# Modulation products in four 32-column strips of the array, with partial sums added by one more product

**Trace summary.** The page is one execution under the profiler, slowest core; times in us unless marked ns, Lnnn a source line. Parts: engine busy times, 40 slices in busy tenths (PEclk is TensorE's granted clock), DMA queues, the critical chain, the costliest instruction groups (busy, mean ns, idle before and its releaser), DMA issues. The chain is left out here.

```text
span 2972.5 us, 25924 instructions
## 1 busy us (share of the span) xinstructions
PE 2301.2 (77%) x6880; PEld 1198.6 (40%) x6880; DVE 1663.3 (56%) x4027; ACT 889.1 (30%) x2675; POOL 968.9 (33%) x772
## 2 busy tenths in 40 slices
PE   6876595898678696978878777978865967877776
PEld 3635352464325362533323233546653622222222
DVE  1654568646685666677435444454446695554555
ACT  1110133434433333333323323222101343333333
POOL 0000233332253334333323333310002335747764
PEclk8887797998789898988999998989977989999999
DMA  6463597997689998989999998962335979999997
GB/s 229 142 198 121 224 411 300 372 400 304 263 345 368 350 390 358 382 334 383 411 386 410 413 382 351 412 236 85 113 106 200 402 302 390 420 395 420 420 421 329
DMA packets 240961, 957.18 MB, mean 322 GB/s; under 512 B 17208, under 2 KB 136120, under 8 KB 141888
## 3 DMA queue, kind: packets, MB, share of 16 engines
q0 software_dynamic: 110592, 805.36, 66.6%
q1 hardware_dynamic: 130256, 150.49, 15.1%
HBM read 954.63 MB, written 1.15 MB: 322 GB/s over the span
## 5 line engine op out<-in xcount | busy, mean ns | idle before, releaser
L755 PE MATMUL expert_sum<-ring,diag 128*128 128x512 f32 x3072 | 1463.2, 623 | 433.5 <-ACT diag L941 432.1
L613 POOL DMA_INDIRECT ring<-in_uv,rows_idx x768 | 968.7, 1261 | 1974.5 <-PE expert_sum L755 849.9
L1339 DVE CUSTOM_DVE_ANT_0 ring<-ring,h 128x1024 f32<-128x1024 f32 x768 | 924.3, 1223 | 766.1 <-DMA ring<-in_uv,rows_idx 762.1
L755 PEld LDWEIGHTS expert_sum<-ring,diag 128*128 128x128 f32 x3072 | 576.6, 197 | 1291.8 <-issue 655.6
L933 ACT ACTIVATE gel<-dots 128x1 f32<-128x1 f32 x768 | 153.7, 200 | 1087.5 <-DVE dots L1339 1087.1
L941 ACT ACTIVATE diag<-con,wexp 128x128 f32<-128x128 f32 x768 | 308.4, 402 | 25.1
L637 PE MATMUL bank<-ht,w 128*128 128x256 f32 x1216 | 273.4, 385 | 5.1 <-ACT ht L846 3.2
L637 PEld LDWEIGHTS bank<-ht,w 128*128 128x128 f32 x1216 | 233.8, 193 | 46.8 <-issue 15.5
L936 ACT ACTIVATE wexp<-gel,gates 128x1 f32<-128x1 f32 x768 | 226.1, 294 | 39.7
L637 PE MATMUL bank<-w,ht 128*128 128x256 f32 x960 | 214.3, 385 | 2.5 <-ACT ht L910 1.5
L637 PE MATMUL bank<-w,cvec 128*2 128x256 f32 x768 | 177.0, 390 | 41.2 <-DMA w<-in_w_mod 41.2
(11 more groups left out here) (148 smaller groups left out, 1185.3 us busy)
## 6 DMA issues: line engine op xcount, KB each, us to landing
w<-in_w_mod SPq DMA_DIRECT2D x48, 1024.0 KB, 10.1
w<-in_w_q SPq DMA_DIRECT2D x24, 1024.0 KB, 6.6
w<-in_ml_w_in SPq DMA_DIRECT2D x18, 1024.0 KB, 6.0
w<-in_ab_w_in SPq DMA_DIRECT2D x14, 1024.0 KB, 5.8
ring<-in_uv,rows_idx POOLq DMA_INDIRECT x768, 13.6
w<-in_ab_w_out SPq DMA_DIRECT2D x8, 1024.0 KB, 9.8
rows<-mod_d SPq DMA_DIRECT2D x14, 512.0 KB, 7.4
w<-in_ml_w_out SPq DMA_DIRECT2D x4, 1024.0 KB, 4.8
```

What stands on the lines that cost most here:

```text
L613: pool.indirect_dma_start(out=ring[:, j % RING, :], out_offset=None, in_=a[f"uv{l}"][:, :], in_offset=bass.IndirectOffsetOnAxis(ap=rows_id ...
L755: mm = pe.matmul(expert_sum[:, c * 512:(c + 1) * 512], diag[:, j % NDIAG, :], ring[:, j, D + c * 512:D + (c + 1) * 512], start=(first and ...
L1339: dve.tensor_tensor_reduce(out=r, in0=r, in1=h[:, t, :], scale=1.0, scalar=0.0, op0=ALU.mult, op1=ALU.add, accum_out=dots[:, b:b + 1]).the ...
```

**Timings so far.**

- time, median of 3 runs: 2975.74 us (2974.53 to 2977.44)
- span of the profiled execution: 2972.5 us
- TensorE products (PE) busy: 2301.2 us, 77%
- VectorE busy: 1663.3 us, 56%
- ScalarE busy: 889.1 us, 30%
- DMA, mean over the span: 322 GB/s
- modulation products, all 768 records: 177.0 us busy, mean 390 ns of one
- expert sums, 3072 records: 1463.2 us busy

**Task.**

```python
def modulate(x, shift, scale):
    return layer_norm(x) * (1 + scale) + shift

def reference(...):
    for i in range(DEPTH):
        mod_l = (jax.nn.silu(c) @ w_mod[i] + b_mod[i])[:, None, :]
        mod_c = (jax.nn.silu(c_ctx) @ w_mod[i] + b_mod[i])[None, None, :]
        sh1l, sc1l, g1l, sh2l, sc2l, g2l = jnp.split(mod_l, N_MOD, axis=-1)
        sh1c, sc1c, g1c, sh2c, sc2c, g2c = jnp.split(mod_c, N_MOD, axis=-1)
        hl = modulate(x, sh1l, sc1l)
        hc = modulate(ctx, sh1c, sc1c)
        # layer 0: mixer_conv_gqa (convolution and attention), layer 1: mixer_mlstm
        x = layer_norm(ALPHA * x + g1l * yl, ln1_g[i], ln1_b[i])
        # peer: each token takes 128 rows of each of two expert tables (8 heads x top 16 of 16384)
        x = layer_norm(ALPHA * x + g2l * peer(modulate(x, sh2l, sc2l), ...), ln2_g[i], ln2_b[i])
        # the same for ctx in layer 0
    return x
```

**Patch.** The two-column stationary operand is padded to 32 columns. Chunk k of the contraction goes to output partitions 32 (k mod 4) and up, so the eight products of a unit make four partial sums of two products each; two units share a bank as its two halves. ScalarE copies the bank to SBUF, and a product with a 128x2 matrix of ones and zeros adds the four partial sums over the partitions (`msum`, one for each pair of units); VectorE then adds the bias for 512 columns at once. Both units of a pair count as used when the pair's bank is full. The stage list, the weights in `COST`, the place of the rope's square root on ScalarE (`rroot`) and the stores of the sums follow the pairs. Three triangular and ones matrices move from `con` to a tile `tri` that is loaded later.

```diff
@@ -54,14 +54,14 @@
 LOWEST = -3.0e38
-C_ID, C_LT, C_UT, C_ONE, C_COS, C_SIN, C_IOTA, C_END = 0, 128, 256, 384, 512, 640, 768, 784
+C_ID, C_COS, C_SIN, C_IOTA, C_SUM, C_ONE, C_END = 0, 128, 256, 384, 400, 402, 403
 Q_VB, Q_GB, Q_CB, Q_LG, Q_LB, Q_CW, Q_MQ, Q_MK, Q_END = 0, 4, 8, 12, 16, 20, 144, 148, 152
 UNIT_STAGES = ("gate", "val", "q", "mq", "mk", "merge", "mv", "mo")
-MODS = 6 * D // UW
+MODS = 6 * D // (2 * UW)
 CONV_PIECES = 8
...
@@ -72,6 +72,11 @@
 def part(st):
     return int(st[0][len(kind(st[0])):])
+
+
+def mod_pairs(l, ks):
+
+    return [st for k in ks for st in [("mod", l, k)] + [("msum", l, k - 1)] * (k > 0 and (l, k) != (0, 4))]
 def order():
...
@@ -85,22 +90,22 @@
         qs, conv = parts("q", 2, 0, s) + [("kv", 0, s)], parts("conv", CONV_PIECES, 0, s)
         sc, av = parts("sc", 4, 0, s), parts("av", 4, 0, s)
         if s == 1:
-            o = ready + qs + [("rope", 0, s)] + [st for pair in zip(sc, av) for st in pair] + conv
+            o = ready + qs + [("rroot", 0, s), ("rope", 0, s)] + [st for pair in zip(sc, av) for st in pair] + conv
         else:
-            mods = [("mod", 0, k) for k in range(8, MODS)]
-            o = ready + [st for pair in zip(conv[:3], qs) for st in pair] + [conv[3]] + mods[:4] + [("rope", 0, s)]
+            mods = [mod_pairs(0, ks) for ks in ((4, 5), (6, 7), (8,), (9, 10), (11,))]
+            o = ready + [st for pair in zip(conv[:3], qs) for st in pair] + [conv[3]] + mods[0] + [("rroot", 0, s), ("rope", 0, s)]
             o += [sc[0], sc[1], av[0], sc[2], av[1], sc[3], av[2], av[3]]
             for c in range(4):
-                o += mods[4 + 3 * c:7 + 3 * c] + [conv[4 + c]]
+                o += mods[1 + c] + [conv[4 + c]]
+            o += [("msum", 0, MODS - 1)]
         o += [("chan", 0, s)] + parts("merge", 4, 0, s) + [("post", 0, s), ("ln2", 0, s)]
         return o + parts("r", 8, 0, s)[:4]
     def picks(t):
         return [(f"pick{x}{half}", t // 4, t) for half in range(2) for x in "ab"]
-    mods = [("mod", 0, k) for k in range(8)]
-    walk = mods[:4] + [("norm", 0, 0)] + mods[4:] + mixer0(0) + picks(0)[:2] + [("begin", 0, 0)]
+    walk = mod_pairs(0, (0, 1)) + [("norm", 0, 0)] + mod_pairs(0, (2, 3)) + [("msum", 0, 3)] + mixer0(0) + picks(0)[:2] + [("begin", 0, 0)]
     q = 0
     def experts(k):
...
@@ -131,7 +136,7 @@
     spread(mixer0(1) + picks(2)[:2], 2 * GPT - 10)
     experts(2)
     first_experts(0, 1, 2)
-    spread([("mod", 1, k) for k in range(MODS)] + [("ln1", 1, 0)]
+    spread([st for k in range(MODS) for st in [("msum", 1, k - 1)] * (k > 0) + [("mod", 1, k)]] + [("msum", 1, MODS - 1), ("ln1", 1, 0)]
            + parts("mk", 2, 1, 0) + parts("mv", 4, 1, 0) + [("mg", 1, 0)], 2 * GPT - 7)
...
@@ -161,7 +166,7 @@
 COST = {"ln1": 12, "gate": 8, "val": 8, "q": 8, "kv": 8, "rope": 14, "sc": 12, "av": 0, "conv": 8, "chan": 12, "merge": 8,
-        "post": 15, "ln2": 12, "r": 10, "picka": 7, "pickb": 9, "mod": 5, "mk": 6, "mv": 6, "mg": 5}
+        "post": 15, "ln2": 12, "r": 10, "picka": 7, "pickb": 9, "mod": 6, "msum": 1, "rroot": 0, "mk": 6, "mv": 6, "mg": 5}
 def sooner(walk, kinds):
...
@@ -169,10 +174,10 @@
     out = []
     for st in walk:
-        if st[0] == "rope" or st[0] == "head3" and "r" in kinds:
+        if st[0] == "rroot" or st[0] in ("rope", "head3") and "r" in kinds:
             behind = len(out)
-            while kind(out[behind - 1][0]) in ("mod", "mo", "og"):
+            while kind(out[behind - 1][0]) in ("mod", "msum", "mo", "og", "rroot"):
                 behind -= 1
             out.insert(behind, st)
         elif st[0] == "experts" and out and out[-1][0] != "experts" and kind(out[-1][0]) in kinds:
...
@@ -199,13 +204,15 @@
     for st in walk:
         name, l, s = st
         k = kind(name)
-        count = {"mod": 1, "ln1": 4, "ln2": 4, "kv": 2, "rope": 3, "chan": 4, "mg": 1, "r": 4, "sc": 4, "gatesum": 1, "turnsum": 1, "score": 2,
+        count = {"mod": 1, "msum": 1, "ln1": 4, "ln2": 4, "kv": 2, "rope": 3, "chan": 4, "mg": 1, "r": 4, "sc": 4, "gatesum": 1, "turnsum": 1, "score": 2,
                  "head": 4, "heads": 4}.get(k, 2 if k in UNIT_STAGES else 0)
         if k == "av":
             count = att_jobs(s) + 1
         base[st] = n
         n += count
-        if k in UNIT_STAGES or k in ("mod", "kv", "mg"):
+        if k == "mod":
+            units += [n - 1, n - 1]
+        elif k in UNIT_STAGES or k in ("kv", "mg"):
             units.append(n - 1)
         elif k == "r":
             units.append(base[st] + 1)
...
@@ -257,7 +264,7 @@
         w = sb("w", [P, NW, KD, UW])
         con = sb("con", [P, C_END])
         col = sb("col", [P, Q_END])
-        cvec = sb("cvec", [P, KD, 2])
+        cvec = sb("cvec", [P, KD, 32])
         kt = sb("kt", [P, TILES * P])
         vv = sb("vv", [P, TILES, P])
         stats = sb("stats", [P, 12])
...
@@ -348,6 +355,8 @@
         att = cut(1024).rearrange("p (r n) -> p r n", r=2)
         ct_ = cut(512)
         normg = cut(1024)
+        tri = cut(3 * P).rearrange("p (m n) -> p m n", m=3)
+        mparts = (ring_all[:, 10 * D:11 * D].rearrange("p (k n) -> p k n", k=2), arena[:, AREA - 1408:AREA - 384].rearrange("p (k n) -> p k n", k=2))
         og = h[:, 0:2, :]
         hh = h[:, 2:4, :]
...
@@ -452,8 +461,8 @@
             def store_mod(l, part):
-                for k in range(8 * part, 8 * part + 8):
-                    job_drained(sp, J["mod", l, k])
+                for k in range(4 * part, 4 * part + 4):
+                    job_drained(sp, J["msum", l, k])
                 src = bms[l][:, part * 2 * D:(part + 1) * 2 * D]
                 sp.dma_start(a["mod_d"][l, :, part * 2 * D:(part + 1) * 2 * D], src).then_inc(loads["modstore"], 16)
...
@@ -469,13 +478,17 @@
             def mod(st):
                 _, l, k = st
-                if l == 1 and k == NW:
+                if l == 1 and k == 0:
+                    for i in range(NW):
+                        unit(a["w_mod"][1], i * UW)
                     sp.wait_ge(eid_ready, 8)
                     sp.dma_start(bms[1], a["b_mod"][1].partition_broadcast(2)).then_inc(loads["bmod"], 16)
                     everywhere(a["ml_b_in"][1024:3088], mlb, "mlb")
-                if l == 1 and k in (10, 18):
-                    store_mod(1, k // 8 - 1)
-                unit(a["w_mod"][l], k * UW)
+                if l == 1 and k in (5, 9):
+                    store_mod(1, k // 4 - 1)
+                for i in range(2 * k, 2 * k + 2):
+                    if i >= NW:
+                        unit(a["w_mod"][l], i * UW)
             def ln1(st):
                 _, l, s = st
...
@@ -583,11 +597,7 @@
             sp.dma_start(con[:, :], a["con"]).then_inc(loads["con"], 16)
             sp.dma_start(col[:, :], a["col"]).then_inc(loads["con"], 16)
-            def mod_first(st):
-                if st[1] or st[2] >= NW:
-                    mod(st)
-
-            walk_all({"mod": mod_first, "ln1": ln1, "gate": gate, "val": val, "q": q, "kv": kv, "chan": chan, "merge": merge,
+            walk_all({"mod": mod, "ln1": ln1, "gate": gate, "val": val, "q": q, "kv": kv, "chan": chan, "merge": merge,
                       "post": post, "ln2": ln2, "r": router, "mq": mlstm_in(0), "mk": mlstm_in(512),
                       "mv": mlstm_in(1024), "mo": mlstm_in(2048), "gatesum": gatesum, "mg": mg}, lambda q, k: None)
             for n in range(2):
...
@@ -656,8 +666,19 @@
                 if st == ("mod", 0, 0):
                     pe.wait_ge(silu_ready, 1)
                 n = J[st]
-                wu = next_unit()
-                group(n, bank(n)[0:2, 0:UW], [(cvec[:, k, :], wu[:, k, :]) for k in range(KD)])
+                open_bank(n)
+                for half in range(2):
+                    wu = next_unit()
+                    for k in range(KD):
+                        j = 32 * (k % 4)
+                        mm = pe.matmul(bank(n)[j:j + 32, half * UW:(half + 1) * UW], cvec[:, k, :], wu[:, k, :],
+                                       start=(k < 4), stop=(k >= 4), skip_group_check=True)
+                mm.then_inc(bank_full[n % NB], 1)
+
+            def msum(st):
+                job_drained(pe, J["mod", st[1], st[2]])
+                n = J[st]
+                group(n, bank(n)[0:2, :], [(con[:, C_SUM:C_SUM + 2], mparts[st[1]][:, st[2] % 2, :])])
             h_tiles = [0]
...
@@ -781,7 +802,8 @@
                 n = J[st]
                 open_bank(n)
                 pe.wait_ge(lf_ready, 1)
-                lt, utr, one = con[:, C_LT:C_LT + P], con[:, C_UT:C_UT + P], con[:, C_ONE:C_ONE + P]
+                pe.wait_ge(loads["tri"], 16)
+                lt, utr, one = tri[:, 0, :], tri[:, 1, :], tri[:, 2, :]
                 before = {(0, t): list(range(t)) for t in range(TILES)}
                 before.update({(1, 0): [1], (1, 1): [], (1, 2): [3, 0, 1], (1, 3): [0, 1]})
                 for t in range(TILES):
...
@@ -863,6 +885,11 @@
                         n = J[st] + 2 * i + j
```

(42 more changed lines are left out.)

**After the run.** Faster: a run takes 0.98% less time than it did.

| | time, us | ratio to before (95% interval) |
|---|---|---|
| before | 2975.72, median of 4 runs (2974.53 to 2977.44) | |
| changed kernel | 2946.19, median of 4 runs (2939.09 to 2947.32) | 0.9902 (0.9881 to 0.9923) |

Both medians are of four runs (the table ahead of the prediction had three of the old kernel). The profiled execution has a span of 2944.8 us.

A forecast was written before the change was run, and what follows sets the result against it. The prediction took waits for weight loads to bound layer 0's modulation and DMA to bound layer 1's experts. 2975.7 us less 3 us (layer 0) and 4 us (layer 1) gave 2969 us, range 2949 to 2986 us.

The forecast's parts named there:

- 3 us for layer 0: Layer 0 modulation: last convolution piece starts some 2 us earlier, opening eight units end about 1 us sooner; 3 us gained.
- 4 us for layer 1: Layer 1, units among experts: the 40 us saved on TensorE are mostly idle time, only holes give back; 4 us gained.
- 391 to 412 GB/s at a DMA share of 1.00 to 1.02: Layer 1 among the experts: DMA runs at this rate and share while TensorE is busy 77 to 88 of 100 us.
- faster products would mostly become waits for weights: Layer 0 pairs: first load issued after the pair before, so 7.0 us a pair against 6.9 us now.
- 1.7 us for a unit: Layer 0 unit on TensorE: half of 3.47 us if only neighbouring strips overlap; 3.5 us without overlap.
- the way to a longer time: Coarser release among experts: 3 us DMA hole at half of twelve pairs, about 2985 us; slower by over 0.2%: 0.25.
- The prediction's 7 us: Whole modulation change: the gains of 3 us in layer 0 and 4 us in layer 1 taken together.

**Why the prediction was wrong.**

**The main cause of the 29.5 us is a change of address that the prediction didn't look at.** The diff reads as one about matrix products, but it also resizes two small constant tensors that lie ahead of the big ring of gathered expert rows. The ring moved from 32 bytes above a multiple of 512 to a multiple of 512 bytes of its partition. With that change of remainder alone, by 480 unused bytes ahead of the ring in the old kernel, the time fell from 2973.3 to 2950.1 us, ratio 0.9923 (0.9898 to 0.9948); with the new kernel's ring put back on a remainder of 32 bytes it took 2968.4 us, ratio to the old kernel 0.9991 (0.9974 to 1.0007). In the last phase, which has no modulation work, DMA is saturated, and a group of 8 gathered slots took 19.95 us with the old place of the ring and 19.63 us with the new one, in either kernel. That is 0.32 us a group; the kernel has 96 groups, so it could be at most 31 us, and 23 us of it arrive in the old kernel. Why the rest doesn't was not tested; ahead of the last phase the DMA engines are not busy all the time, so a group there need not wait for its gathers. The other 6 us of the 29.5 us are no firm gain: with both kernels run again side by side the changed one was 21.0 us faster (2949.9 against 2970.9 us, ratio 0.992, 0.989 to 0.9949).

Among the places that were run, multiples of 256 bytes are fast: with the ring 32, 64 and 256 bytes above a multiple of 512 the new kernel's group took 19.96, 19.88 and 19.62 us and the kernel 2968.4, 2963.7 and 2946.6 us; 128 bytes above was not run. A gathered row is 8192 bytes. The Trainium skill, page "DMA: Bandwidth & Descriptors", section "How a descriptor splits into AXI transactions", says that a descriptor is cut into transactions of 256 bytes on 256-byte boundaries, and that one that starts between two boundaries begins with a transaction from the boundary below; it words this for reads. By that, an estimate from the page, if writes split alike: a row 32 bytes off the boundary is 33 transactions and not 32, 3.1% more of them, but only 257 beats of 32 bytes and not 256, 0.4% more. The measured loss is 1.6%, between the two. The rule fits which of the places that were run are fast; that this splitting is the reason is not shown: no run here shows the transactions themselves, or why 64 bytes lose a little less than 32.

**The step that failed: the sum took the rate of the gathers as given.** The prediction was 2975.7 us less 3 us for layer 0 and 4 us for layer 1, with no term for the pace of the gathers: it read 391 to 412 GB/s at a DMA share of 1.00 to 1.02 among the experts as a limit that the change leaves alone, and gave no reason why it would stay. It was the limit for that destination address. With the ring alone moved, the old kernel ran at 412 and 419 GB/s in the same two windows; the changed kernel, with other work in them, at 399 and 405 GB/s. The clean number is that of the last phase, 420 against 427 GB/s. The term should have been about -23 us, and it was put at nothing.

**Layer 0, said to give 3 us, gave about that, in part by luck.** The forecast was that faster products would mostly become waits for weights, since both units of a pair are released together: 5.3 us for a load and 1.7 us for a unit, 7.0 us a pair against 6.9 us. In the new trace pairs follow each other in 6.4 to 8.2 us, and eight of the last nine units start behind a wait for their load of 1.1 to 3.8 us. The turn behind the stretch starts 6.2 us earlier in the first pair of traces (204.5 against 210.7 us), but over all traces the five with strips have it at 204.5 to 207.5 us, mean 206.0, and the two with the old scheme at 208.9 and 210.7 us, mean 209.8: 3.8 us. The first copy of row numbers for a gather, behind all of layer 0's modulation work, comes 3.7 us earlier (mean 330.7 against 334.5 us). Two terms of the reasoning were off, in opposite directions. A unit takes 1.07 us and not 1.7 us, as all four strips overlap and not only neighbours: 3.62 us / 1.07 us is 3.4 times. Against it, TensorE waits more than it works in part of the stretch (5.96 us of work in 14 us), and its granted clock is 0.55 in the 7 us behind them, where a unit takes 1.94 us and the summing product behind it 1.92 and not 1.02 us. The release is not the only thing that holds the loads back: in those 14 us the DMA engines had a share of 1.01 at 331 GB/s, against 0.69 at 225 GB/s in the old kernel. The Trainium skill, page "TensorE: Matmul & The Clock Gate", Part 3 on packing small matmuls, says that products in different column strips run at the same time and gives 2.38 times for three strips; this trace agrees that they overlap, with 3.4 times for four.

**Layer 1, said to give 4 us, gave none that can be shown.** TensorE's busy time for the modulation fell from 177.0 to 69.8 us in the whole kernel, but among the experts the DMA engines pace the work. TensorE's waits for modulation weights between 1360 and 1800 us rose from 29.7 us in three waits to 49.1 us in seven. That the coarser release, which the prediction named as the way to a longer time, is the reason is likely but not shown, as no run has strips without it. A load still landed sooner than before (25.2 against 38.9 us). With the ring on a multiple of 512 in both kernels, the old products started their first gather later than the new ones (copies at 333.7 and 328.9 us), and at the last group ahead of the mLSTM stages the two were nearly level (1904.95 and 1904.17 us), but at the first group behind these stages the new kernel was 5.0 us ahead again (2259.30 and 2254.35 us). A second trace of the new kernel had 329.7, 1908.7 and 2258.5 us. With the ring 32 bytes off in both, a lead of 3.7 us became 5.8 and then 7.0 us at the same three points. Those are single traces, and they differ in sign, so what layer 1 does is open within about 4 us. The prediction's way to a longer time, a hole of 3 us at half of twelve pairs, would have been 18 us on top of 2969 us, 2987 and not 2985 us; no such loss arrived.

**What the strips are worth depends on what they are compared with.** With all products in one strip, and the pairs, copies and summing products kept, the kernel took 2980.6 us, 31 us more than with four strips (2949.9 us) and 30.5 us more than the old scheme with the same kind of ring address (2950.1 us). In layer 0 a pair then took 9.0 us, and the first copy for a gather came at 358.5 us, 24.8 us later than in the old scheme and 29.6 us later than with strips: most of the loss is made there. So the structure around the strips, its coarser release included, costs 30 us and the strips return 31 us. The net is small: the ratio to the old kernel is 0.9991 (0.9974 to 1.0007) with the ring 32 bytes off in both, and at the fast places the new kernel's 0.9902, 0.992 and 0.9904 stand against 0.9923 for the old scheme. All four comparisons lean to a gain, of 1 to 6 us, in line with the 3.7 us of layer 0, and none is clear of its interval. The prediction's 7 us for it lies just inside the first interval (0.9974 is 7.7 us).

**What to carry to other kernels.**

When a diff resizes or moves any tensor in SBUF, compare the start addresses of the big DMA destinations before and after, by remainder of 256 bytes (0 was fast here, 32 and 64 were slow), before reading its effect off the part that it is about; and where a loop that no line of the diff touches runs at another pace in the trace, test the address alone with a few unused bytes. Where DMA is saturated, align the destination of the largest stream first: here it gave more than the rewrite. When products get faster behind a small pool of load buffers, expect much of the gain to turn into waits; whether releasing each buffer on its own would keep more of it was not run.

**What the runs showed of the hardware that was not expected.**

- A gather of 8 KB rows into SBUF ran at 427 to 428 GB/s with the destination on a multiple of 256 bytes and at 420 to 422 GB/s with it 32 or 64 bytes off, at a DMA share of 1.01 in each case.
- Eight fp32 products of two records each, with a 128x32 stationary operand and 128x256 weights, took 1.07 us over four 32-column strips and 3.64 us in one strip: 3.4 times.
- In layer 0 of the changed kernel 5.96 us of TensorE work in 14 us were followed by a granted clock of 0.55 over 7 us, and the same 16 records took 1.94 and not 1.07 us; in the old kernel TensorE worked through the same 21 us and kept 1.00.
